# A residual block pair: the last turn of the first mixer reordered, and two weight units split ahead of their projection

**Trace summary.** One profiled execution on the slowest core, in us unless ns is written; L12 is line 12 of the kernel. 1 busy time (PEld: TensorE's weight loads), 2 busy tenths in 40 slices (PEclk: granted clock), 3 DMA queues, 4 the chain that ended last, 5 costly groups with the idle time before them and its releaser, 6 DMA issues.

```text
span 2394.5 us, 31190 instructions
## 1 busy us (share of the span) xinstructions
PE 2358.4 (98%) x11056; PEld 1904.8 (80%) x11056; DVE 1297.9 (54%) x1841; ACT 994.8 (42%) x1481; POOL 155.3 (6%) x137
## 2 busy tenths in 40 slices
PE   9999999999999899999999999999999999999998
PEld 8888887777777788888877778888877767888887
DVE  5444346566666644443374566554248996655424
ACT  4222224766667532232243444333234454433322
POOL 0000002334433000000000000000000000000000
PEclk9999999999999999999999999999999999999999
DMA  4322322222222222233222223233312222223321
GB/s 166 96 96 95 119 92 91 79 86 98 75 100 77 77 94 96 98 107 105 70 97 90 88 71 97 95 98 113 96 45 98 80 71 71 92 93 104 111 97 48
DMA packets 62185, 219.94 MB, mean 92 GB/s; under 512 B 7664, under 2 KB 12272, under 8 KB 62112
## 3 DMA queue, kind: packets, MB, share of 16 engines
q1 hardware_dynamic: 60944, 216.86, 27.5%
q10 hardware_dynamic: 1168, 2.12, 0.3%
HBM read 216.83 MB, written 2.12 MB: 91 GB/s over the span
## 4 chain that ended last, share of the span: by engine, by line
PE 85%; DVE 7%; ACT 5%; issue 3%; DMA 0%; ACTq 0%; DVEq 0%; SPq 0%
PE bank L1927 26%; PE bank L1928 26%; PE bank L1929 26%; DVE wL L1920 1%; PE bank L582 1%; ACT m_prob L239 1%; ACT wH L1915 1%; DVE m_prob L364 1%; PE bank L625 1%; PE bank L1024 0%; PE bank L1052 0%; PE bank L2310 0%; PE bank L2309 0%; PE bank L2308 0%; PE bank L1034 0%
## 5 line engine op out<-in xcount | busy, mean ns | idle before, releaser
L1927 PE MATMUL bank<-H,wH 128*128 128x512 f32 x3012 | 1189.9, 395 | 9.8 <-DVE wL L1920 6.0
L1929 PE MATMUL bank<-H,wL 128*128 128x512 f32 x3012 | 1173.7, 390 | 0.0
L1928 PE MATMUL bank<-L,wH 128*128 128x512 f32 x3012 | 1173.1, 389 | 0.0
L1920 DVE TENSOR_TENSOR wL<-raw,wH 128x1024 fp32r<-128x1024 f32 (+1 forms) x361 | 470.2, 1309 | 613.3 <-ACT wH L1915 613.1
L1927 PEld LDWEIGHTS bank<-H,wH 128*128 128x128 f32 x3012 | 566.3, 188 | 139.7 <-issue 17.1
L1929 PEld LDWEIGHTS bank<-H,wL 128*128 128x128 f32 x3012 | 565.8, 188 | 119.7
L1928 PEld LDWEIGHTS bank<-L,wH 128*128 128x128 f32 x3012 | 566.2, 188 | 117.6 <-issue 4.1
L1915 ACT ACTIVATE wH<-raw 128x1024 fp32r<-128x1024 f32 (+1 forms) x361 | 396.5, 1106 | 215.8 <-PE bank L1929 206.1
L2124 ACT ACTIVATE H<-prod 128x512 f32 (+1 forms) x88 | 55.7, 632 | 243.9 <-DVE prod L2189 243.9
L2169 DVE TENSOR_TENSOR gate_s<-bank,rstd 128x512 f32<-128x512 f32 x88 | 60.8, 691 | 107.5 <-PE bank L1929 107.3
L2189 DVE TENSOR_TENSOR prod<-silu_g,bank 128x512 f32<-128x512 f32 x88 | 60.3, 685 | 80.2 <-PE bank L1929 74.1
(11 more groups left out here) (275 smaller groups left out, 1691.4 us busy)
## 6 DMA issues: line engine op xcount, KB each, us to landing
raw<-in_w_ffn_gu SPq DMA_DIRECT2D x88, 512.0 KB, 3.4
raw<-in_w_in SPq DMA_DIRECT2D x56, 512.0 KB, 3.5
raw<-in_w_ffn_down SPq DMA_DIRECT2D x32, 704.0 KB, 4.1
raw<-in_w_up_2a SPq DMA_DIRECT2D x44, 512.0 KB, 3.4
raw<-in_w_up_2b SPq DMA_DIRECT2D x44, 512.0 KB, 3.4
raw<-in_w_in_even SPq DMA_DIRECT2D x24, 512.0 KB, 4.3
raw<-in_w_in_odd SPq DMA_DIRECT2D x24, 512.0 KB, 3.5
raw<-in_w_down_2a SPq DMA_DIRECT2D x16, 704.0 KB, 4.2
```

Of the source, the lines that this page charges most:

```text
L1920: dve.tensor_tensor(w_l, raw_at(st, j), w_h.bitcast(F32), ALU.subtract).then_inc(S.lo_done, 1)
L1927: pe.matmul(out, w_h, xh[:, k0 + k], start=start and k == ks[0], stop=False)
L1928: pe.matmul(out, w_h, xl[:, k0 + k], start=False, stop=False)
L1929: last = pe.matmul(out, w_l, xh[:, k0 + k], start=False, stop=stop and k == ks[-1])
```

**Old kernel.**

- median of three runs: 2396.55 us
- profiled execution, its own time: 2396.3 us
- its span: 2394.5 us
- TensorE (PE) busy: 2358.4 us, 98%
- VectorE (DVE) busy: 1297.9 us, 54%
- ScalarE (ACT) busy: 994.8 us, 42%
- mean granted TensorE clock over the span: 0.997
- start to start of two matmuls of 512 columns: 0.23 us

**Computes.**

```python
h = _rmsnorm(x, norm_mix)
xr, gr, q, k, v, ga, gb = jnp.split(h @ w_in, splits, axis=-1)
xc = _centred_dwconv(xr, conv_w, conv_b)
y_lru = (scan_forward(xc) + scan_backward(xc)) * gelu(gr)      # gated linear recurrences
y_att = _neighbourhood_attention(rms(q), rms(k), v, rpb)       # softmax in windows, 16 heads
y = sigmoid(ga) * y_lru + sigmoid(gb) * y_att
x = x + y @ w_out
x = x + 0.5 * _swiglu(_rmsnorm(x, norm_ffn2), w_ffn2_gu, w_ffn2_down)
...
# later, in the third mixer
y_c = silu(layer_norm(conv(a * sigmoid(gate))))                # four tiles, 0 to 3
y_d = stick_breaking(q, k, v)                                  # four tiles, 4 to 7
mix = concat([y_c, y_d]) @ w_out_odd
```

**Patch.** In the first mixer's last turn, VectorE runs the first scan behind the first two score tiles instead of ahead of them, and divides the projection's fourth unit (slot 6) ahead of the second recurrence instead of last. TensorE cuts the partial fourth unit in three: one input tile behind each of the last two transposes of probabilities, the others behind the last value products. The first two units of the projection's second body get places of their own (extra tiles 8 and 9, free by then) and are divided within the mixer: both high parts ahead of the last two copies of transposed probabilities on ScalarE, one low part before and one after the mixer's closing operations on VectorE. In the third mixer, late tile 0 goes ahead of the last value products, for all four units.

```diff
@@ Stream.slot
+        if isinstance(i, int) and i == 1 and j < self.ahead:
+            return None
         return self.first[j] if isinstance(i, int) and i == 0 else self.split[j]
@@ gated_recurrence_mixer, ScalarE, last turn
                 act_probs(act, p, 2)
                 act_probs(act, p, 3)
+                k.split_hi(act, after, 1, 0)
+                k.split_hi(act, after, 1, 1)
                 return
@@ VectorE: dve_lru(p, d) is now dve_lru_input(p, d), then dve_lru_scan(p, d)
@@ VectorE, last turn
             if not units:
-                dve_lru(dve, p, 0)
+                dve_lru_input(dve, p, 0)
                 slot(5)
                 dve_scores(dve, p, 0)
                 dve_scores(dve, p, 1)
                 dve_scale(dve, p, 0)
                 dve_scale(dve, p, 1)
-                dve_lru(dve, p, 1)
+                dve_lru_scan(dve, p, 0)
                 dve_scores(dve, p, 2)
                 dve_scores(dve, p, 3)
                 dve_scale(dve, p, 2)
                 dve_scale(dve, p, 3)
+                slot(6)
+                dve_lru(dve, p, 1)
                 dve_y1(dve, p)
-                slot(6)
                 return
...
         body(N - 1, False, True)
+        k.split_lo(dve, after, 1, 0)
         dve_tail(dve, N - 1)
         dve_low(dve, N - 1)
+        k.split_lo(dve, after, 1, 1)
@@ TensorE, last turn
                 unit(5)
                 pe_pv_pair(pe, p, 0)
                 pe_probT(pe, p, 2)
+                k.proj_start(pe, after, 3, site.y, early[:1])
                 pe_probT(pe, p, 3)
+                k.proj_start(pe, after, 3, site.y, early[1:2], False)
                 pe_pv_pair(pe, p, 1)
-                unit(6)
+                k.proj_start(pe, after, 3, site.y, early[2:], False)
                 return
@@ third mixer, TensorE
         fill(3)
+        y_ready(pe)(0)
+        for j in range(4):
+            k.proj_start(pe, after, j, site.y, (0,), False)
         pv(3, 3)
...
-    return Names(sp=sp, ..., y_ready=y_ready, late=(0, 1, 2, 3, 7), outer=2)
+    return Names(sp=sp, ..., y_ready=y_ready, late=(1, 2, 3, 7), outer=1)
@@ build
-    OUT1 = Stream(t["w_out"], 2, 4, 8, early=True)
+    OUT1 = Stream(t["w_out"], 2, 4, 8, early=True, extra=8, ahead=2)
@@ proj_act (and proj_dve with split_lo)
                 for j in range(4):
-                    split_hi(act, st, i, j)
+                    if not (isinstance(i, int) and i == 1 and j < st.ahead):
+                        split_hi(act, st, i, j)
```

More of the change, by code:

```diff
@@ L73, with __init__ @@
     newest = None
-    def __init__(self, dram, bodies, per, K, early=False, extra=None, split=None, first=None, banks=None):
+    def __init__(self, dram, bodies, per, K, early=False, extra=None, split=None, first=None, banks=None, ahead=0):
         self.dram, self.bodies, self.per, self.K, self.extra = dram, bodies, per, K, extra
@@ L81, in __init__ @@
         self.bank = {4: (0, 1, 2, 3), 5: (0, 1, 2, 3, 0), 6: (0, 1, 2, 3, 0, 1), 7: (0, 1, 2, 3, 0, 1, 2)}[per] if banks is None else banks
+        self.ahead = ahead
         self.n0 = Stream.units_before
@@ L385, in dve_lru, with dve_lru_input @@
     def dve_lru(dve, p, d):
+        dve_lru_input(dve, p, d)
+        dve_lru_scan(dve, p, d)
+    def dve_lru_input(dve, p, d):
         dve.wait_ge(M.t2_sqrt, 2 * p + (d + 1))
@@ L391, in dve_lru, with dve_lru_scan @@
         dve.scalar_tensor_tensor(ti[:, d], la[:, d], 1.0, ti[:, d], ALU.add, ALU.mult).then_inc(M.lru, 1)
+    def dve_lru_scan(dve, p, d):
         dve.wait_ge(M.lru, 6 * p + (3 * d + 2))
@@ L1762, in pool @@
         pass
-    return Names(sp=sp, act=act, dve=dve, pe=pe, pool=pool, y_ready=y_ready, late=(0, 1, 2, 3, 7), outer=2)
+    return Names(sp=sp, act=act, dve=dve, pe=pe, pool=pool, y_ready=y_ready, late=(1, 2, 3, 7), outer=1)
 def build(nc, t):
@@ L1899, in split_at @@
             if slot is None:
-                return tuple(x[:, j - 2] for x in extras[st.extra])
+                return tuple(x[:, j % 2] for x in extras[st.extra])
             return tuple(w[:, slot * st.K * P:(slot + 1) * st.K * P] for w in (wH, wL))
@@ L2470, in body @@
                 for j in range(4):
-                    split_lo(dve, st, i, j)
+                    if not (isinstance(i, int) and i == 1 and j < st.ahead):
+                        split_lo(dve, st, i, j)
                     take(before if j < 2 else i, (j - 2) % 4)
```

**Estimate beforehand.** The prediction took TensorE, busy for 98% of the span, to bound the kernel. Its gains of 4.9 + 2.1 + 0.2, about 7.2 us, led to 2389.4 us, with a range of 2387.4 to 2392.6.

**After the run.** The edit hardly moved the run time (-0.28%).

The changed kernel takes 2390.35 us (median of 10 runs, 2389.79 to 2391.68); the kernel before, run beside it, 2397.06 us (10 runs, 2396.15 to 2398.82). The ratio is 0.9972, 95% interval [0.9964, 0.998]: 6.7 us or 0.3% less, a small gain, but clear of the interval. The profiled execution took 2390.54 us.

The account below looks back on a forecast made before the run.

Parts of the forecast that it names:

- The wait for the low part and the slow clock behind it: Before the second body's first unit: TensorE's 3.45 us wait goes and the clock stays up, about 4.9 us gained.
- The last turn: First mixer's last turn: of three TensorE waits, 1.84 + 0.78 + 0.69 = 3.3 us, about 2.1 us remain as gain.
- the scan's whole gain: Last turn: the 1.51 us scan, moved behind the scores, brings the first probabilities about 1.4 us earlier.
- The late tile as the new limit: First mixer's end: VectorE's closing product begins at about 801.6; TensorE, some 3 us earlier, waits about 0.9 us.
- The third mixer: TensorE's 1.49 us wait there hardly shrinks, as tile 0 is ready only about 0.3 us before the products: 0.2 us.
- Nothing gives it back: Behind the changed part TensorE is full, so the summed gain of about 7.2 us is kept.
- The way to a slower kernel: Mixer's end: delayed probabilities and late tile stop TensorE over 5 us more, the clock falls, about 2402 us; slower 0.03.

**Why the prediction was right, and where a step was off.**

It forecast 2389.4 us, 7.2 us less than the 2396.55 us it started from, within 2387.4 to 2392.6. Measured were 2390.35 us, 6.7 us less than the kernel before beside it. In the traces the gain is read between two marks that both kernels have, TensorE's gate matmuls ahead of the first mixer's last turn and the first column sum behind the projection: 81.27 us before, 74.46 us after, 6.81 less. (The late tile below is the projection's eighth input tile, which the mixer finishes last; the partial unit is a weight unit multiplied with the other seven.)

The main cause: two weight units of the projection's second body are divided within the mixer, in places of their own, instead of behind the late tile. With this alone the stretch between the marks got 5.03 us shorter and the kernel took 2392.87 us against 2397.46. Before, TensorE could have followed the late tile at 809.26 us and stood until 812.87 us for the first unit's low part, then ran at a granted clock of 0.55 over 3.2 us.

- **The wait for the low part and the slow clock behind it, forecast at 4.9 us: right, 5.03 us measured.** Standing still cost 812.87 - 809.26 = 3.6 us. The rest is the clock's. With 15 idle matmuls in the wait and nothing else changed, the clock stayed at 1.00 and the stretch got 1.35 us shorter, though the unit started at the same moment. (As a time, 2395.86 us against 2398.09, that run can't be told from no gain, so the 1.35 us is the trace's.) Of the clock the Trainium skill (TensorE: Matmul & The Clock Gate, "What's actually happening") says that only half and full speed exist on its gate. The trace agrees: matmuls of 512 columns started 0.43 us apart in the slow stretch and 0.23 us apart outside, and 0.55 is a stretch of mostly half speed.
- **The last turn, forecast at 2.1 us of its 3.3 us of waits: a little too large.** The matmul behind the late tile could start 1.8 us earlier (807.56 against 809.26, and the profiled run was 0.08 us late already at the gates). Alone, the reordered turn shortened the stretch by 2.22 us, in an execution whose slow clock behind the wait cost 0.3 us more than before; the extra low part then takes some back. The count was off in two places. It put the scan's whole gain of about 1.4 us on the first probabilities; they came 1.0 us earlier (1.1 from the gates). The scan, which overlapped the last of GpSimd's four instructions (779.7 to 784.6 us), had taken 1.51 us instead of its usual 1.22; now the low part of a unit stands in that moment and takes 1.63 instead of 1.22, so that the slowing only changed its victim. And it let TensorE reach the end of the partial unit some 3 us earlier, at 803.5, where it came at 804.2: 1.0 us from the earlier probabilities and 1.4 us from the two pieces of the partial unit that now fill the other two waits, 2.4 in all.
- **The late tile as the new limit, forecast with a wait of 0.9 us: right in kind, smaller in size.** VectorE's closing product began at 801.81 (forecast 801.6), but TensorE waited 0.35 us only, since it came to that point at 804.2 and not at 803.5. With the reordered turn alone, without the extra low part, the product began at 800.64 and TensorE didn't wait.
- **The third mixer, forecast at 0.2 us: missed, it was nothing.** Its new order put one late tile ahead of the last value products, to shorten TensorE's wait of 1.49 us there. The wait went to 1.24 us as counted, but the stretch around it, read where the clock was 1.00, stayed at 20.23 us (20.24 before). The new order breaks the row of 512-column matmuls once more, and each time the first of them behind other work takes 0.31 to 0.34 us to the next start instead of 0.23, with about 0.1 us more ahead of the other work.
- **Nothing gives it back: right.** From the column sum of 840.14 (833.41 after) to that of 1200.21 (1193.48 after) both kernels take 360.07 us. Later the traces part by up to 1.3 us: a half clock at the end of the third mixer cost one profiled execution of the changed kernel 1.25 us and another nothing, and waits for weights at the third mixer's start came to 0.7 us in the one and 1.6 us in the other.
- **The way to a slower kernel, by delayed transposes of probabilities and a delayed late tile, didn't come about.** The two high parts on ScalarE took 2.00 us, ended at 795.76 us, and ScalarE then stood 1.76 us until the next transposes ended: they delayed nothing. The extra low part did delay the late tile, but TensorE stood 0.35 us for it and not over 5.

Open is a difference of about 1 us in the medians. The changed kernel without the third mixer's part had 2389.39 us and the changed kernel 2390.35 and 2390.27 us, but beside the kernel before on their own chips the first and the last have the same ratio, 0.9968. They lie 8.1 and 7.8 us under it, where the marks show 6.85 and 6.79; no line of the traces places that further microsecond.

**What to carry to other kernels.**

Where one stage's last results feed the next stage, look for weight preparation that waits in order behind those results though it needs none of them; a free place in memory lets it move ahead, where its engines are idle anyway. Price a wait of TensorE by its length plus the slow clock that may follow, and tell the two apart with idle matmuls. And count every engine's queue up to the point where they meet: the unit put ahead of VectorE's closing product kept it at 801.8 us, where it began at 800.6 without that unit.

**What the runs showed of the hardware.**

- The moments at which the clock falls are not a property of the kernel alone. Two profiled executions of the same changed kernel: in one, the granted clock was 0.67 from 1959 to 1964 us, in the other 1.00, with the same wait of 1.8 us just before. On this the Trainium skill (TensorE: Matmul & The Clock Gate, "What's actually happening") says that the clock's observer runs freely and does not start anew with a kernel; the two executions agree with that. The fall made a piece of 20.23 us 1.25 us longer, so a changed stretch is better compared between two marks close around it than by the span.
- Yet not every fall is loose. Behind a wait of 2.17 us for a column sum, at 1776 to 1784 us, all four profiled executions with the early units had granted clocks of 0.61 to 0.96 over stretches of 4 us, and the four without had 1.00 behind the same wait. Why is open.
- An idle spot need not end in a slow clock: the kernel before stood 1.84 us at 788 us and again 1.8 us at 1962 us with 1.00 behind both; in another run the same 1.84 us was followed by 0.67 over 792 to 796 us.
- A low part of 128x1024 took 1.63 us instead of 1.22 where its start overlapped a GpSimd instruction on tiles of its own, and a scan of 512 took 1.51 instead of 1.22 in the same place of the kernel before. A product of 128x512 wholly beside GpSimd, just ahead of them, took 1.63 us in both kernels instead of 0.69. What the two engines share is not shown by these runs.
